# A two-layer hybrid decoder trunk on eight cores: the setup phase is dissolved into the pipeline

## The chip, the cores and the metric

One Trainium2 chip, eight cores, each with its own TensorE (PE), VectorE (DVE), ScalarE (ACT), GpSimd (POOL) and SyncE (SP). The 32 sequences are dealt out four to a core; all cores run the same program and exchange nothing. The metric is device time of the slowest core, in microseconds.

## The reference, cut to what matters

```python
D_MODEL = 1024; BATCH = 32; SEQ = 2048; DEPTH = 2; N_MEM = 256   # 8 HGRN2 heads of 128, 4 memory heads of 128
kv = layer_norm(mem, mem_ln_g, mem_ln_b) @ w_mem_kv              # keys and values of the memory, for both layers
mem_k, mem_v = kv[..., :512], kv[..., 512:]
for layer in range(2):
    z = x @ w_in[layer]                                          # 4 x 1024 mixer columns | 512 memory queries
    za, zb, zc, zg, zx = split(z)
    mix = hgrn2_mixer(za, zb, zc, zg, lb, norm_w) if layer == 0 else short_conv_mixer(za, zb, zc, zg, conv_w)
    xa = mem_cross_attn(zx, mem_k, mem_v)                        # softmax over 256 memory tokens, 4 heads
    y = concatenate([mix, xa]) @ w_out[layer]                    # 1536 -> 1024
    x = layer_norm(DN_ALPHA * x + y, ln_g[layer], ln_b[layer])
```

`hgrn2_mixer` is a gated linear recurrence (decay, scores and state per head, then a per-head RMS norm times `silu(zg)`); `short_conv_mixer` is `zb * conv3(zc * zh) * silu(zg)`, causal along the sequence.

## The kernel before

**Tiles and steps.** A core's 4 x 2048 tokens are cut into 16 blocks `sb` of 512 (`ST`). In each block layer 0 has eight *units* (one per HGRN2 head) and layer 1 eight units (one per 128 channels of the convolution). The program is one software pipeline of 146 steps s = 8 it + j (L428). In step s run unit u = s of layer 0, the second half of unit u - 1, unit v = s - 14 of layer 1, one head of one memory read (`memory_read`), and one 128-row tile of an output projection with residual and layer norm (`out_tile`). In steps 0 to 13 layer 1 has no unit, and in steps 0 to 9 there is no output tile; from step 18 on every step is full.

**Weights.** A step uses nine weight *parts* of 128x1024 (128 partitions): four of layer 0's unit, one of the memory query, four of layer 1's unit. SP loads each in bfloat16 from the DRAM tensor `winB` into a ring of 12 slots `wp` (`load_part`), after the projection that last used the slot. The output weights `wo` (two halves) are reloaded from `woutB` when the tiles change layer, twice in eight steps (`load_out`).

**Setup.** The inputs are float32. GpSimd first issues DMAs that cast DRAM to DRAM: `w_in` into `winB`, `w_out` into `woutB` (`cast_head`, `cast_reads`, `cast_out`; layer 0 ahead of the pipeline, layer 1 in steps 0 to 8), and `wkv` into SBUF. SP loads all norms and parameters (`sync_setup`), then eight blocks of 128 memory rows. Each block is normalised (`vector_setup`, `scalar_setup`, one `pow` on GpSimd), transposed on TensorE, and multiplied with `wkv` into the keys `KT` and values `VV` of all four sequences (`tensor_setup`). Every engine runs its setup ahead of its loop, and TensorE, ScalarE and VectorE also wait for all keys or values.

**Order in a step.** All five queues are written out by hand and run in order. TensorE fills the PSUM banks A to D in turn with projections (`project`, L323 to L328), and banks E to H with the rest; a bank must be drained before it is filled again. For unit u - 1 it does `unit_scores`, `unit_state`, `unit_out` (into bank H, tile "o") and `unit_square_sums` (bank H again). ScalarE squares "o" into `sqb`, copies it with the norm weight into `t1` (`unit_squares`), and one step later makes `rs` (`unit_rms`). VectorE multiplies `t1`, `rs` and the gate `gf` into the concatenated tile `cat` in step u + 2, between `unit_scan` and `unit_keys` (`unit_out`). `conv_product` (VectorE) drains bank `zc`; ScalarE's next step starts with `conv_tap2` and `conv_gate`, then `unit_forget`, `unit_query`, `unit_gate`. GpSimd does `gate`, `rstd` (a one-column `pow` that `normalise` waits for) and small copies, and issues the load of the next block of x (`load_x`, a casting DMA) at j = 0.

## Time and profile before

| what | us |
|---|---|
| median of 3 runs | 3487.36 |
| fastest of them | 3480.73 |
| the profiled execution | 3479.07 |
| its span (slowest core; the others 3462.6 to 3476.6) | 3478.0 |
| TensorE busy | 3114.9 (90%) |
| VectorE busy | 2267.1 (65%) |
| ScalarE busy | 1962.7 (56%) |
| GpSimd busy | 425.5 (12%) |

The page cuts the span into 40 slices of 87 us. TensorE's busy tenths read `0045778999999999999999999999999999999997`: nothing in the first two slices, a ramp over the next five, then 9 to the last. The DMA row reads `9729474466575656...`: full at the start, then near 6. A busy TensorE is not one at its peak, since matmuls overlap; so its waits and the granted clock are read beside it.

### The profile page before, as it was taken

To read this page: it belongs to the slowest core of one execution; us is meant where nothing else is said; L and a number is where in the kernel's file an instruction comes from. 1 tells how busy PE (TensorE), PEld (TensorE's weight loads), DVE (VectorE), ACT (ScalarE), POOL (GpSimd) and SP (SyncE) were. 2 spreads that over 40 slices of the span, in tenths; PEclk is the share of its full clock that TensorE was granted. 3 is DMA by queue.
4 is the path that set the end of the run, shared out by engine and by line. 5 is a ranking of instruction groups with operands and counts; after the bars stand their busy time and mean duration, and the time that the engine had idled before them with its cause. 6 is when DMAs were issued, how large, how long until landed. Compare 5 with 4: busy or idle time off the path is not lost.

```text
span 3478.0 us, 65027 instructions; the slowest of 8 cores (3462.6 to 3478.0 us)
## 1 busy us (share of the span) xinstructions
PE 3114.9 (90%) x19584; PEld 1625.8 (47%) x19584; DVE 2267.1 (65%) x4365; ACT 1962.7 (56%) x3051; POOL 425.5 (12%) x579
## 2 busy tenths in 40 slices
PE   0045778999999999999999999999999999999997
PEld 0022434555555555555555555555555555555443
DVE  0132556777777777777777777777777777777665
ACT  0023756666666666666666666656666666666533
POOL 1000000111111111111111111111111111111121
PEclk9977989999999999999999999999999999999999
DMA  9729474466575656565665656565556556555552
GB/s 139 96 72 134 122 146 131 140 183 195 166 206 174 192 187 187 165 177 178 189 192 171 193 185 191 180 196 169 167 184 186 186 178 193 183 180 171 188 181 89
DMA packets 245586, 586.25 MB, mean 169 GB/s; under 512 B 30592, under 2 KB 46976, under 8 KB 244352
## 3 DMA queue, kind: packets, MB, share of 16 engines
q1 hardware_dynamic: 227344, 538.04, 49.5%
q0 software_dynamic: 17904, 44.04, 10.1%
q8 instruction: 171, 2.80, 0.3%
q14 instruction: 167, 1.37, 0.1%
HBM read 558.91 MB, written 92.27 MB: 187 GB/s over the span
## 4 chain that ended last, share of the span: by engine, by line
PE 84%; SPq 4%; DVE 4%; issue 3%; ACT 3%; POOL 1%; another core or an unknown queue 1%; DVEq 0%; DMA 0%; ACTq 0%; POOLq 0%
PE pbA L327 13%; PE pbB L327 12%; PE pbC L327 12%; PE pbD L327 11%; PE pbB L406 5%; PE pbA L406 5%; PE pbC L406 4%; PE pbD L406 4%; SPq L989 2%; SPq L990 2%; PE pbE L390 2%; PE pbF L394 2%; PE pbB L337 2%; PE pbA L337 1%; PE pbC L337 1%
## 5 line engine op out<-in xcount | busy, mean ns | idle before, releaser
L912 POOL TENSOR_TENSOR lnmv<-lnmv,mhalf 128x1 f32<-128x1 f32 x128 | 183.1, 1430 | 1812.9 <-DVE lnmv L798 1812.9
L327 PE MATMUL pbA<-xTb,wp 128*128 128x512 bf16 x1152 | 273.5, 380 | 0.0
L327 PE MATMUL pbB<-xTb,wp 128*128 128x512 bf16 x1152 | 272.1, 379 | 0.0
L327 PE MATMUL pbC<-xTb,wp 128*128 128x512 bf16 x1152 | 272.1, 379 | 0.0
L327 PE MATMUL pbD<-xTb,wp 128*128 128x512 bf16 x1152 | 272.1, 379 | 0.0
L830 DVE TENSOR_TENSOR cat_c<-sg,cv 128x512 bf16<-128x512 f32 x128 | 88.6, 692 | 222.1 <-POOL sg L930 221.1
L327 PE MATMUL pbB<-xTa,wp 128*128 128x512 bf16 x896 | 213.3, 381 | 19.0 <-DMA wp<-winB 19.0
L327 PE MATMUL pbA<-xTa,wp 128*128 128x512 bf16 x912 | 222.6, 388 | 1.1 <-ACT VV L492 1.0
L327 PE MATMUL pbC<-xTa,wp 128*128 128x512 bf16 x912 | 219.8, 385 | 3.0 <-DMA wp<-winB 3.0
L730 DVE SCALAR_TENSOR_TENSOR W<-W,dg,pbG 128x128 f32<-128x128 f32 x480 | 164.5, 343 | 81.8 <-PE pbG L361 81.8
L930 POOL TENSOR_TENSOR sg<-zaf,sg 128x512 f32<-128x512 f32 x128 | 169.1, 1321 | 333.8 <-ACT sg L600 333.8
L806 DVE SCALAR_TENSOR_TENSOR xres<-xres,lnmv,lnb 128x1024 f32<-128x1024 f32 x128 | 164.4, 1284 | 65.9 <-POOL lnmv L912 65.3
L327 PE MATMUL pbD<-xTa,wp 128*128 128x512 bf16 x864 | 204.4, 379 | 0.0
L606 ACT ACTIVATE cv<-ub,convw 128x512 f32<-128x512 f32 x128 | 92.4, 722 | 190.3 <-DVE ub L814 190.3
L544 ACT ACTIVATE sqb<-pbH 128x512 bf16<-128x512 f32 x128 | 76.4, 597 | 213.4 <-PE pbH L371 211.2
L794 DVE BATCH_NORM_STATS2 lnst<-xres 128x6 f32<-128x512 f32 x256 | 177.7, 694 | 26.3
L288 PE MATMUL pp_tr<-ident,mtb 128*128 128x128 bf16 x64 | 8.0, 305 | 204.3 <-DVE mtb L674 204.3
L723 DVE TENSOR_SCALAR Ub<-W,dg 128x128 bf16<-128x128 f32 x512 | 145.2, 284 | 43.9 <-DVE W L730 3.7
L327 PEld LDWEIGHTS pbA<-xTb,wp 128*128 128x128 bf16 x1152 | 111.3, 98 | 126.5 <-issue 1.7
L327 PEld LDWEIGHTS pbD<-xTb,wp 128*128 128x128 bf16 x1152 | 110.9, 98 | 126.0
L327 PEld LDWEIGHTS pbC<-xTb,wp 128*128 128x128 bf16 x1152 | 110.9, 98 | 126.0
L600 ACT ACT_TABLE_LOAD x122 | 156.5, 1283 | 23.1 <-PE pbD L327 6.0
(183 smaller groups left out, 6526.4 us busy)
## 6 DMA issues: line engine op xcount, KB each, us to landing
wp<-winB SPq DMA_DIRECT2D x1152, 256.0 KB, 3.4
wo<-woutB SPq DMA_DIRECT2D x120, 768.0 KB, 6.1
xres<-x SPq DMA_DIRECT2D x128, 512.0 KB, 4.2
x<-xres SPq DMA_DIRECT2D x64, 512.0 KB, 4.3
y<-xres SPq DMA_DIRECT2D x64, 512.0 KB, 4.0
winB<-w_in POOLq DMA_DIRECT2D x18, 1024.0 KB, 77.3
xTa<-xt POOLq DMA_DIRECT2D x16, 1024.0 KB, 15.0
woutB<-w_out POOLq DMA_DIRECT2D x4, 1536.0 KB, 103.7
```

The lines of the kernel that those rows point to most:

```text
L327: mm = T.matmul(p[:], lhsT=wp[:, kc, :], rhs=xT[:, kc, :], start=(kc == 0), stop=(kc == 7))
L337: mm = T.matmul(p[:, cs], lhsT=xT[:, kc, cs], rhs=wp[:, kc, :], start=(kc == 0), stop=(kc == 7))
L406: mm = T.matmul(p[:], lhsT=rows[:, tt * 128:(tt + 1) * 128], rhs=k.wo[:, half, kc, :], start=(kc == 0), stop=(kc == 11))
L600: A.activation(out=k.sg[:], in_=k.psum("zs", v)[:], func=AF.Silu).then_inc(k.drain("zs", v), 1)
L606: A.activation(out=k.cv[:], in_=k.ub[:, 2:ST + 2], func=AF.Copy, scale=k.convw[:, 2, c:c + 1]).then_inc(S["cv0"], 1)
L723: V.tensor_scalar(out=k.Ub[:, cs], in0=W[:], scalar1=dg[:, 4 + c:5 + c], scalar2=None, op0=ALU.mult).then_inc(S["ub"], 1)
L730: V.scalar_tensor_tensor(out=W[:], in0=W[:], scalar=dg[:, 4 + c:5 + c], in1=ds[:, cs], op0=ALU.mult, op1=ALU.add).then_inc(S["state"] if c ...
L794: V.bn_stats(out=st[:, half, :], in_=xr[:, hs]).then_inc(S["lnst"], 1)
L806: V.scalar_tensor_tensor(out=xr[:], in0=xr[:], scalar=mv[:, 2:3], in1=k.lnb[l][:], op0=ALU.mult, op1=ALU.add).then_inc(S["lnout"], 1)
L830: V.tensor_tensor(out=k.cat("c", v), in0=k.sg[:], in1=k.cv[:], op=ALU.mult).then_inc(S["conv"], 1)
L912: P.tensor_tensor(out=mv[:, 2:3], in0=mv[:, 1:2], in1=k.mhalf[:], op=ALU.pow).then_inc(S["lnrstd"], 1)
L930: P.tensor_tensor(out=k.sg[:], in0=k.zaf[:], in1=k.sg[:], op=ALU.mult).then_inc(S["mgate"], 1)
```

## The change

There is no setup phase. (1) A weight part that is used for the first time (104 of them: 72 of `w_in`, 24 of `w_out`, 8 of `w_mem_kv`) is loaded by SP in float32 (512 KB) into a staging tile; GpSimd casts it into its `wp` slot (`cast`); SP writes the slot back to `winB`, `woutB` or `wkvB` (256 KB), from where later uses load it. The five staging tiles are `lng[1]`, `lnb[1]` and the three `xres` tiles; from step 9 on only the first two. (2) The keys and values are made in the pipeline: those of sequence 0 in steps 0 to 4, those of sequences 1 to 3 one part a step in it = 3, 7 and 11, from memory rows loaded two to eight steps earlier; `KT` and `VV` have two buffers, `mt` and `mtb` one. (3) `wp` has 9 slots instead of 12. (4) `unit_out` runs in step u + 1, behind `read_out` and ahead of `conv_product`, and reads "o" from PSUM; `t1` and its copy are gone, `unit_rms` comes one step earlier, the square sums go to bank G and ahead of the projection `zb`. (5) `load_x` is issued at j = 4; the output weights are stored in 2 KB rows.

```diff
-NPARTS = 12
+NPARTS = 9
+        early = sum(len(self.casts[s]) for s in range(8))
+        for f in range(len(self.first_use)):
+            t = f % 5 if f < early else f % 2
+    def memory_parts(self, s):
+        it, j = divmod(s, 8)
+        if it == 0 and 1 <= j <= 4:
+            return [("k", 0, j - 1), ("w", 0, j - 1)]
+        sq = (it + 1) // self.nsub
+        if it >= 1 and (it + 1) % self.nsub == 0 and sq < self.nseq:
+            return [("k", sq, j) if j < 4 else ("w", sq, j - 4)]
+        return []
+    def out_pieces(self, s):
+        if s in (2, 3):
+            return [("o", 0, s - 2)]
+        if 4 <= s < 9:
+            return [("o", 0, 2 * s - 6), ("o", 0, 2 * s - 5)]
+        if 10 <= s < 22:
+            return [("o", 1, s - 10)]
+        return []
+    k.stage = [k.lng[1], k.lnb[1]] + k.xres
@@ tensor_program
-        p, full = open_bank("H", "ss", u)
+        p, full = open_bank("G", "ss", u)
...
-        pe.wait_ge(S["conv" if l else "cat"], 8 * sb + 8)
+        pe.wait_ge(S["conv" if l else "drained_H"], 8 * sb + 8)
...
+        if k.memory_rows(s, 2):
+            memory_transposes(*k.memory_rows(s, 2))
+        for part in k.memory_parts(s):
+            if part[0] == "k":
+                memory_keys(part)
+            else:
+                memory_values(part)
...
-        if conv:
-            project((1, v, 1), k.xTb)
         if ends:
             unit_square_sums(u - 1)
         if conv:
+            project((1, v, 1), k.xTb)
             project((1, v, 2), k.xTb)
@@ scalar_program
-        A.activation(out=k.t1[:], in_=k.psum("o", u)[:], func=AF.Copy, scale=k.normw[:, 1:2]).then_inc(k.drain("o", u), 1)
...
+    memory_norm(0, 0)
+    memory_norm(0, 1)
     for s in range(k.nsteps):
...
-        if k.has_unit(u - 2):
-            unit_rms(u - 2)
...
             read_den(*read)
+        if k.has_unit(u - 1):
+            unit_rms(u - 1)
@@ vector_program
+    memory_stats(0, 0)
...
+    memory_shift(0, 0)
+    memory_affine(0, 0)
+    memory_stats(0, 1)
+    memory_shift(0, 1)
+    memory_affine(0, 1)
...
     def unit_out(u):
-        dve.wait_ge(*k.drained("o", u))
         dve.wait_ge(S["rs"], u + 1)
-        V.tensor_tensor(out=k.t1[:], in0=k.t1[:], in1=k.rs[:], op=ALU.mult).then_inc(S["t1"], 1)
+        V.tensor_tensor(out=k.rs[:], in0=k.rs[:], in1=k.gf[u % 2][:], op=ALU.mult).then_inc(S["rsg"], 1)
...
-        V.tensor_tensor(out=k.cat("h", u), in0=k.t1[:], in1=k.gf[u % 3][:], op=ALU.mult).then_inc(S["cat"], 1)
+        dve.wait_ge(S["sq"], u + 1)
+        V.scalar_tensor_tensor(out=k.cat("h", u), in0=k.psum("o", u)[:], scalar=k.normw[:, 0:1], in1=k.rs[:], op0=ALU.mult, op1=ALU.mult).then_inc(k.drain("o", u), 1)
@@ pool_program
+    def cast(part):
+        f, n = k.cast_no[part], k.part_no[part]
+        if n >= NPARTS:
+            old = k.part_list[n - NPARTS]
+            if old[0] != "o":
+                pool.wait_ge(*k.full(*projection(old)))
+            if old in k.cast_no:
+                pool.wait_ge(*k.written_back(old))
+        pool.wait_ge(S[f"stage{k.stage_of[f]}"], 16 * k.stage_turn[f])
+        P.tensor_copy(k.wp[n % NPARTS][:].rearrange("p k j -> p (k j)"), k.stage[k.stage_of[f]][:]).then_inc(S["recast"], 1)
+    def memory_affine(sq, mc):
+        n = 2 * sq + mc
+        pool.wait_ge(S["mnorm"], n + 1)
+        P.tensor_tensor(out=k.mt[:], in0=k.mt[:], in1=k.mlg[:], op=ALU.mult).then_inc(S["mscale"], 1)
...
+        P.tensor_tensor(out=k.mtb[:], in0=k.mt[:], in1=k.mlb[:], op=ALU.add).then_inc(S["mtb"], 1)
...
+        if s > 8:
+            for part in k.casts[s]:
+                cast(part)
+        if k.memory_rows(s, 2):
+            memory_affine(*k.memory_rows(s, 2))
-        if j == 0 and it + 1 < k.nsb:
+        if j == 4 and it + 1 < k.nsb:
             load_x(it + 1)
+        if s < 8:
+            for part in k.casts[s + 1]:
+                cast(part)
         if k.out_tile(s):
             rstd(k.out_tile(s))
@@ sync_program
+    def store_parts(upto):
+        while state["stored"] <= upto:
+            part = k.first_use[state["stored"]]
+            sp.wait_ge(S["recast"], state["stored"] + 1)
...
+        if part in k.cast_no:
+            f = k.cast_no[part]
+            if k.stage_before[f] is not None:
+                sp.wait_ge(S["recast"], k.stage_before[f] + 1)
+            Y.dma_start(out=k.stage[k.stage_of[f]][:], in_=weights_f32(k, part)).then_inc(S[f"stage{k.stage_of[f]}"], 16)
+            if f >= 3 and k.stage_before[f] is not None:
+                store_parts(k.stage_before[f])
+            return
...
+    load_memory(0, 0)
+    Y.dma_start(out=k.lbl[:], in_=k.lbl_d[:, :, :]).then_inc(S["lbl"], 16)
...
+    for part in k.parts(0)[:4]:
+        load_part(part)
+    Y.dma_start(out=k.mlg[:], in_=k.mg_d[0:1, :].partition_broadcast(128)).then_inc(S["affine"], 16)
+    Y.dma_start(out=k.mlb[:], in_=k.mb_d[0:1, :].partition_broadcast(128)).then_inc(S["affine"], 16)
+    load_memory(0, 1)
...
+        if s == 21:
+            sp.wait_ge(S["recast"], len(k.first_use))
+            load_norm(1)
```

`load_memory` waits until the block before has left `mt` (the semaphore `mtb`). How the order of instructions moves is shown at three places. First SP's queue from the program's start, before:

```order
L985 DMA mlg<-mem_ln_g 128x1024
L986 DMA mlb<-mem_ln_b 128x1024
L988 DMA lbl<-hgrn_lb_logits 128x16x1
L989 DMA convw<-conv_w 128x24x1
L990 DMA normw<-hgrn_norm_w 128x1
L993 DMA mt<-mem 128x1024 x8
L1004 DMA wp<-winB 128x1024 x48
```

and now (a load into `lng`, `lnb` or `xres` from a weight tensor is a staged first use, `winB<-wp` a write-back):

```order
L1174 DMA mt<-mem 128x1024
L1181 DMA lbl<-hgrn_lb_logits 128x16
L1183 DMA normw<-hgrn_norm_w 128x1
L1122 DMA lng<-w_in 128x1024
L1122 DMA lnb<-w_in 128x1024
L1122 DMA xres<-w_in 128x1024 x2
L1186 DMA mlg<-mem_ln_g 128x1024
L1187 DMA mlb<-mem_ln_b 128x1024
L1174 DMA mt<-mem 128x1024
L1122 DMA xres<-w_in 128x1024
L1122 DMA lng<-w_in 128x1024
L1111 DMA winB<-wp 128x1024
```

Eight memory loads became two, with the first four weights between them, and step 1's weights stand behind the second. Next GpSimd's queue at a step in which layer 1's weights are used for the first time, before (two steps):

```order
L925 COPY halo<-ub 128x2
L930 TENSOR_TENSOR sg<-zaf,sg 128x512
L917 MEMSET ub 128x2
L925 COPY halo<-ub 128x2
L930 TENSOR_TENSOR sg<-zaf,sg 128x512
```

and now (step 18: `gate`, `halo_in`, its six casts, the affine pair of a memory block, the `pow` of `rstd`, `halo_out`):

```order
L1026 TENSOR_TENSOR sg<-zaf,sg 128x512
L1013 MEMSET ub 128x2
L1038 CAST wp<-lng 128x1024
L1038 CAST wp<-lnb 128x1024
L1038 CAST wp<-lng 128x1024
L1038 CAST wp<-lnb 128x1024
L1038 CAST wp<-lng 128x1024
L1038 CAST wp<-lnb 128x1024
L1047 TENSOR_TENSOR mt<-mt,mlg 128x1024
L1050 TENSOR_TENSOR mtb<-mt,mlb 128x1024
L1008 TENSOR_TENSOR lnmv<-lnmv,mhalf 128x1
L1021 COPY halo<-ub 128x2
```

The `pow` that `normalise` waits for, and the affine pair that TensorE's transposes wait for, stand behind the casts. Last VectorE's queue in a full step, from `unit_scan` on, before (`t` is `t1`, `ub` the product of the convolution):

```order
L743 TENSOR_TENSOR Dt<-lf,rho 128x512
L745 COPY bcar<-lf 128x1
L746 TENSOR_TENSOR dg<-rho 128x4
L749 MEMSET rho 128x1
L768 TENSOR_TENSOR t<-t,rs 128x512
L774 TENSOR_TENSOR cat_h<-t,gf 128x512
L758 SCALAR_TENSOR_TENSOR ktb<-thf,En 128x512
L763 SCALAR_TENSOR_TENSOR qtb<-qf,lbp,Dt 128x512
```

```order
L806 SCALAR_TENSOR_TENSOR xres<-xres,lnmv,lnb 128x1024
L783 TENSOR_TENSOR cat_x<-pbE,rden 128x512
L814 TENSOR_TENSOR ub<-pbB,bcp 128x512
L820 SCALAR_TENSOR_TENSOR cv<-ub,convw,cv 128x512
```

and now, the same two places:

```order
L860 TENSOR_TENSOR Dt<-lf,rho 128x512
L862 COPY bcar<-lf 128x1
L863 TENSOR_TENSOR dg<-rho 128x4
L866 MEMSET rho 128x1
L875 SCALAR_TENSOR_TENSOR ktb<-thf,En 128x512
L880 SCALAR_TENSOR_TENSOR qtb<-qf,lbp,Dt 128x512
```

```order
L926 SCALAR_TENSOR_TENSOR xres<-xres,lnmv,lnb 128x1024
L902 TENSOR_TENSOR cat_x<-pbE,rden 128x512
L885 TENSOR_TENSOR rs<-rs,gf 128x512
L893 SCALAR_TENSOR_TENSOR cat_h<-pbH,normw,rs 128x512
L934 TENSOR_TENSOR ub<-pbC,bcp 128x512
```

The two operations of `unit_out` moved from ahead of `ktb` to ahead of `conv_product`, behind the residual and the norm.

## Rows read from the trace of the kernel before

**Rows 1.** Stretches: busy us (count) PE, PEld, DVE, ACT, POOL; granted clock; DMA; GB/s.

```profile
155.62:277.14 121.52, 52.21 (x256) 28.06 (x257) 40.69 (x77) 23.88 (x26) 9.21 (x17) 0.75 0.35 80
277.14:439.06 161.92, 102.80 (x728) 56.42 (x729) 71.19 (x170) 90.15 (x140) 2.44 (x4) 0.84 0.68 131
439.06:586.27 147.21, 116.29 (x788) 63.66 (x787) 87.91 (x185) 83.19 (x129) 7.55 (x9) 0.91 0.55 131
586.27:3200.00 2613.73, 2595.14 (x16571) 1361.84 (x16569) 1894.45 (x3670) 1651.71 (x2590) 345.02 (x453) 1.00 0.60 182
```

**Rows 2.** Timeline of SP's queue: start, us, what it issues.

```profile
86.56 69.02 SPq L990 DMA_DIRECT2D normw<-hgrn_norm_w  x1
155.62 74.21 SPq L993 DMA_DIRECT2D mt<-mem  x8
```

**Rows 3.** Timeline of PE: a key projection, and the first projections of steps 0, 5, 8.

```profile
183.14 1.03 PE L297 MATMUL pp_a<-memT,wkv 128*128 128x256 bf16 x8 [0.68 <-DVE KT L677]
277.14 1.89 PE L327 MATMUL pbA<-xTa,wp 128*128 128x512 bf16 x8 [1.03 <-ACT VV L492]
...
377.12 1.89 PE L327 MATMUL pbB<-xTa,wp 128*128 128x512 bf16 x8
...
423.60 2.24 PE L327 MATMUL pbA<-xTa,wp 128*128 128x512 bf16 x8
```

**Rows 4.** Waits of PE from 277 to 587 us: us in total, times, longest.

```profile
PE pbB L337 <- DMA wp<-winB: 10.2, 1, 10.2
```

**Rows 5.** DMA issues: line engine op xcount, KB each, median us to landing.

```profile
xres<-x SPq DMA_DIRECT2D x128, 512.0 KB, 4.2
...
mlb<-mem_ln_b SPq DMA_DIRECT2D x1, 512.0 KB, 27.1
```

**Rows 6.** Timeline of DVE in the setup: one memory block.

```profile
159.66 1.29 DVE L661 BATCH_NORM_STATS2 mstat<-mt 128x6 f32<-128x512 f32 x2 [1.75 <-DMA mt<-mem]
...
164.01 1.23 DVE L671 TENSOR_TENSOR mt<-mt,mlg 128x1024 f32<-128x1024 f32 x1 [1.51 <-ACT mt L485]
165.34 1.23 DVE L674 TENSOR_TENSOR mtb<-mt,mlb 128x1024 bf16<-128x1024 f32 x1
```

**Rows 7.** Stretch of 20 us about a reload of `wo`, columns as in group 1.

```profile
1564.00:1584.00 20.00, 20.00 (x106) 9.57 (x105) 14.81 (x26) 11.38 (x20) 3.04 (x4) 1.00 0.84 291
```

**Rows 8.** By line and form, POOL: busy us, mean ns of one | idle before, releaser.

```profile
L876 POOL CAST ones<-tmpf 128x128 bf16<-128x128 f32 x1 | 0.3, 279 | 0.0
L895 POOL TENSOR_TENSOR mmv<-mmv,mhalf 128x1 f32<-128x1 f32 x8 | 4.4, 550 | 238.7 <-DVE mmv L666 238.7
L930 POOL TENSOR_TENSOR sg<-zaf,sg 128x512 f32<-128x512 f32 x110 | 146.3, 1330 | 293.5 <-ACT sg L600 293.5
```

**Rows 9.** Timeline of a steady step: PE, ACT, DVE, POOL, each in order of time.

```profile
1508.21 1.89 PE L327 MATMUL pbB<-xTa,wp 128*128 128x512 bf16 x8
...
1515.85 1.89 PE L327 MATMUL pbB<-xTa,wp 128*128 128x512 bf16 x8
...
1520.60 1.89 PE L406 MATMUL pbD<-wo,cat_c 128*128 128x512 bf16 x8
...
1528.16 1.89 PE L327 MATMUL pbC<-xTb,wp 128*128 128x512 bf16 x8
...
1503.76 0.63 ACT L577 ACTIVATE rden<-rden 128x512 f32<-128x512 f32 x1
...
1511.92 0.60 ACT L509 ACTIVATE qf<-pbC 128x512 f32<-128x512 f32 x1 [1.09 <-PE pbC L327]
1514.10 0.60 ACT L514 ACTIVATE gf<-pbD 128x512 f32<-128x512 f32 x1 [1.58 <-PE pbD L327]
...
1502.76 1.28 DVE L803 SCALAR_TENSOR_TENSOR xres<-xres,lnmv,lng 128x1024 f32<-128x1024 f32 x1
...
1506.76 0.69 DVE L814 TENSOR_TENSOR ub<-pbD,bcp 128x512 f32<-128x512 f32 x1 [0.31 <-PE pbD L327]
...
1502.99 1.45 POOL L912 TENSOR_TENSOR lnmv<-lnmv,mhalf 128x1 f32<-128x1 f32 x1 [17.25 <-DVE lnmv L798]
...
1510.49 1.26 POOL L930 TENSOR_TENSOR sg<-zaf,sg 128x512 f32<-128x512 f32 x1 [2.67 <-ACT sg L600]
```

More of the change, by code:

```diff
@@ L92, in __init__ @@
         self.tile_of_step = {}
+        self.casts = {s: [] for s in range(self.nsteps)}
+        self.first_use = []
+        seen = set()
         for s in range(self.nsteps):
@@ L95, in __init__ @@
                 self.part_no[part] = len(self.part_no)
+                if weight_rows(part) not in seen:
+                    seen.add(weight_rows(part))
+                    self.casts[s].append(part)
+                    self.first_use.append(part)
             if self.memory_read(s):
@@ L137, in parts, with ready, written_back @@
             out += [(1, s - 14, a) for a in (0, 1, 2, 3)]
-        return out
+        return out + self.out_pieces(s)
+    def ready(self, part):
+        if part in self.cast_no:
+            return self.sem["recast"], self.cast_no[part] + 1
+        return self.sem[f"part{self.part_no[part] % NPARTS}"], 16 * self.loads_of[part]
+    def written_back(self, part):
+        return self.sem[f"back{self.part_no[part] % NPARTS}"], 16 * self.backs_of[part]
     def full(self, *name):
@@ L189, in constant_tiles, with weights_bf16, tiles @@
+def weights_bf16(k, part):
+    kind, l, row = weight_rows(part)
+    return k.woutB[l, row, :, :] if kind == "o" else k.wkvB[row, :, :] if kind == "kv" else k.winB[l, row, :, :]
+def tiles(k, es):
     k.ident = k.sb(es, "ident", [128, 128], BF16)
@@ L267, in projection @@
 def projection(part):
+    if part[0] in ("k", "w"):
+        return part
     l, u, a = part
@@ L619, in scalar_program @@
             unit_value(u)
-        if k.has_unit(u - 2):
-            unit_rms(u - 2)
+        if s == 0:
+            memory_columns(0, 0)
+        for part in k.memory_parts(s):
+            if part[0] == "k":
+                memory_keys(part)
+            else:
+                memory_values(part)
         if read:
@@ L946, in pool_program @@
         if k.out_tile(s):
             rstd(k.out_tile(s))
+        if k.memory_rows(s):
+            memory_rstd(*k.memory_rows(s))
         if k.has_unit(v):
             halo_out(v)
[L952 to L965 removed]
@@ L1002, in load_part @@
-        if n >= NPARTS:
-            sp.wait_ge(*k.full(*projection(k.part_list[n - NPARTS])))
-        Y.dma_start(out=k.wp[n % NPARTS][:].rearrange("p k j -> p (k j)"), in_=k.winB[part[0], part_row(part), :, :]).then_inc(S[f"part{n % NPARTS}"], 16)
+        if n >= NPARTS and k.part_list[n - NPARTS] in k.cast_no:
+            store_parts(k.cast_no[k.part_list[n - NPARTS]])
+        if part in k.cast_no:
[6 more added lines that the diff above has]
+            return
@@ L1006, in load_out @@
+        home = k.home[weight_rows(part)]
+        store_parts(k.cast_no[home])
+        sp.wait_ge(*k.written_back(home))
+        old = k.part_list[n - NPARTS]
+        if old[0] != "o":
+            sp.wait_ge(*k.full(*projection(old)))
+        if old in k.cast_no:
+            sp.wait_ge(*k.written_back(old))
+        Y.dma_start(out=k.wp[n % NPARTS][:].rearrange("p k j -> p (k j)"), in_=weights_bf16(k, part)).then_inc(S[f"part{n % NPARTS}"], 16)
     def load_out(l, sb, half):
-        sp.wait_ge(S[f"cast{18 + 2 * l + half}"], 16)
```

425 lines of the change are left out of this document (228 added, 197 removed).

## Prediction

> **What bounds the kernel now.** I read the table of stretches first [rows 1]. From 586 us on the run is one regime: TensorE is busy 2595.1 of 2613.7 us (99.3%) at the full granted clock, so there only work added to TensorE, or a wait on it, can lengthen the run. Before that TensorE has much time to spare: it is busy 52 of 121.5 us from 156 to 277 us, 103 of 162 us up to 439 us and 116 of 147 us up to 586 us, in all three at a mean granted clock below 1.00, and ahead of 156 us it has nothing to do. The reader should see that a sixth of the run, its first 586 us, is not paced by TensorE. What paces it: SP's row shows that its tiny parameter loads stand behind the weight-casting DMAs; the issue of `normw` alone holds SP for 69 us, and the first memory block is asked for only at 155.62 us [rows 2]. Then eight memory blocks are normalised and projected one after the other, and step 0's first projection starts at 277.14 us [rows 3]. From there TensorE waits at times for weight DMAs, once for 10.2 us [rows 4]. Where it does not, a step takes (423.60 - 377.12) / 3 = 15.5 us (steps 5 to 7) [rows 3]: the chain of one unit through the engines, not TensorE's own work, which is five projections of at most 1.89 us and little else.
>
> **The change part by part, against the profiled 3478.0 us.**
>
> *Start.* Everything before 277.14 us goes, and a shorter chain takes its place. VectorE and ScalarE have the two blocks of sequence 0 ahead of their first unit, with one `mt` tile, so the blocks follow each other. Block 0 needs `mlb`, which SP issues behind one memory block and four weight loads; before, it stood behind about as many bytes, was issued at 5.8 us and took 27.1 us [rows 5], so 33 us is the upper bound. The lower one is 17 us: 7 loads of 512 KB and the input tile, about 5.8 MB, at 346 GB/s (below). I take 25. The affine pair takes 2 x 1.23 us, then SP may load block 1 (4.2 us, as a residual tile of its size [rows 5]), and from its landing to ScalarE's part done it is 4.2 us, to `mtb` done 6.9 us [rows 6]. So ScalarE is free for unit 0 at 25 + 2.6 + 4.2 + 4.2 = 36 us. Before, it was needed one projection, 1.9 us [rows 3], after step 0's start, so this equals a start at 34 us: 243 us saved (235 to 251).
>
> *Steps 0 to 8.* They took 161.9 us [rows 1]. Now 52 weights more must come in float32 and go back in bfloat16, 0.786 MB each, with 4 MB of other loads: 45 MB. The busiest stretch of the steady part moved 291 GB/s at a DMA share of 0.84 [rows 7], so 346 GB/s at 1.0: 130 us, or 155 us at 291. GpSimd must cast 52 times 128x1024. No row has this size: a 128x128 cast takes 279 ns, eight of them 2.23 us; a 128x512 product reads as many values (2 x 512) in 1.33 us [rows 8]. I take 1.5 us, nearer the second, since a row of the first kind is mostly start-up; 78 us in all, so GpSimd alone sets nothing. The chain sets 9 x 15.5 = 140 us, or 134 without the `t` copy (0.7 us) that the change takes off it. But casts meet VectorE: GpSimd's one-column `pow` takes 550 ns in the setup [rows 8] and 1.45 us in a steady step, where it starts while VectorE does a product of two SBUF tiles (VectorE 1502.76 for 1.28 us; `pow` 1502.99 for 1.45 us) [rows 9]. So an operation of GpSimd that reads SBUF waits for a VectorE operation with two SBUF inputs, and I must expect the reverse. Five such operations (scan, `Dt`, `ktb`, `qtb`, `rs`x`gf`) lie on a unit's chain; if each finds a cast half done, a step gains 5 x 0.75 = 3.7 us and takes 19. Nine steps: 171 us, +9 (134 to 203, so -28 to +41).
> The Trainium skill ("SBUF — State Buffer", Who interferes with whom) says that the two share one port pair as an exclusive lock, held for the whole instruction, whoever starts first. By that rule the `pow` waited for the product, and the trace agrees; by it alone the sum would be that of rival (a), 52 us more.
>
> *Steps 9 to 15* (147.2 us [rows 1]): the DMA wait of 10.2 us [rows 4] belonged to the casting DMAs and goes: -10.
>
> *Steps 14 to 21.* Five or six casts a step now go through two staging tiles, ahead of `rstd` on GpSimd. Per step, counted from its first projection (1508.21 in the step shown [rows 9]): the gate ends 3.5 us in, two weights are staged by then, and each further pair costs a load of 4.2 us [rows 5] and 1.5 us a cast; the last convolution weight is ready 16 us in, and TensorE wants the one before it 20 us in (1528.16). Late next is `rstd` behind the last cast, at 17.5 to 19 us where it now starts 18 us in, and behind it `normalise` and `conv_product`. At step 21 SP also waits for the last cast, and loads `lng[1]` ahead of step 22's weights. Together +15 (0 to 45). Worse are the two blocks of sequence 1: in steps 18 and 21 their affine pair (2 x 2.66 us, twice a 512-column product [rows 8]) stands behind the step's casts and ends some 22 us in, while TensorE wants the block's transposes at 7.6 us (1515.85) [rows 9] and everything of the step behind them waits: 2 x 14 = +28 (14 to 32).
>
> *Memory inside the pipeline.* For sequences 1 to 3, 24 parts of eight 256-column matmuls, 1.03 us at the full clock [rows 3], fall where TensorE is 99.3% busy, so nothing hides them: 24.7 us, of which the tails overlap and to which 6 x 8 transposes add about as much. +25 (22 to 29). For the four blocks of sequences 2 and 3 GpSimd's affine pair has only the gate ahead of it and ends 9 us in, 1.5 after TensorE's wish: +6 (0 to 14).
>
> *Nine weight slots and `wo` in 2 KB rows.* A weight is now asked for when the same part of the step before has been used, nearly a step ahead, against 4.2 us to landing for twice its size [rows 5]: nothing. `wo` is asked for at its step's start, not half a step earlier: 3.1 MB and one weight at 346 GB/s are 10 us plus about 2, from 1.7 us before the step; the second half is wanted 12.4 us in (1520.60) [rows 9]. +6 over 30 reloads (0 to 30).
>
> *`unit_out` one step earlier, without `t`.* ScalarE loses one copy a step; VectorE keeps two operations of 0.69 us but does them just ahead of `conv_product`. Now `conv_product` starts at 1506.76 [rows 9]. The `rs` pair, as long as the `rden` pair (0.60 + 0.63 us), can follow it; `rden` ends at 1504.39, so `rs` is there at about 1505.9, `read_out` is over at 1506.4, and two operations and a hand-off later, at 1508.0, comes `conv_product`: 1.2 us late, less up to 0.8 us that VectorE gains by not doing `unit_out` ahead of `ktb`. What is late next is ScalarE's `cv`, `sg`, `thf`; it sits idle 1.09 us before `qf` and 1.58 us before `gf` [rows 9]. So 2.7 us of delay cost nothing: 0.
>
> *Sum.* 3478.0 - 243 + 9 - 10 + 15 + 28 + 25 + 6 + 6 = 3314 us. The median of the runs shown is 3487.36, 9.4 above the profiled span, so I forecast 3323 us.
>
> **The rivals.**
> (a) *Casts and two-input operations exclude each other fully.* If each of the five waits for a whole cast, 5 x 1.5 = 7.5 us, steps 0 to 8 take 23 us each: 207, +36. In steps 14 to 21 the casts (six of 1.5 us) add to VectorE's 17 us a step (1894.5 of 2613.7 us busy [rows 1], steps of 23.4), 26 where TensorE needs 23.4, less what GpSimd's waits for loads let through: 8 x 2 = +16. Together 3375 us. For it speaks the `pow` row; against it that GpSimd can be finished early in a step. Chance 0.15.
> (b) *The first steps are bound by the memory.* At the rate of the old steps 0 to 8 (131 GB/s at a share of 0.68 [rows 1], 193 at 1.0) the 45 MB take 233 us, 62 more than 171: 3385 us. Against it: that stretch was full of casting DMAs, which are gone. Chance 0.13.
> (c) *Two staging tiles starve steps 10 to 21.* If only one load is in flight, each of 48 casts costs 4.2 + 1.5 + 0.4 = 6.1 us, 293 us where those twelve steps have about 250: +43, 3366 us. Chance 0.08.
> (d) *The other side: `conv_product` is late in every step.* If `rs` comes later than I work out, each of 112 steps with a convolution grows by the delay above 2.7 us. At a delay of 4.2 us the gain is gone (1.5 x 112 = 168, against the 164 that 3323 lies below the median), above 4.8 us the kernel is over 2% slower (2.1 x 112 = 235: 3558 us). It would take a sum of squares that follows the last projection instead of preceding it. Chance 0.05.
> (e) *No friction at the start.* Steps at 15.5 us and an early `mlb`: 3323 - 8 - 31 - 15 = 3269 us. Chance 0.09.
>
> **How the numbers follow.** My forecast has 0.50, the rivals 0.15, 0.13, 0.08, 0.05 and 0.09. From 3255 to 3410 us are all but (d) and the cases in which several of (a), (b), (c) and a late `wo` meet. Faster by over 2% (about what a measurement can tell from no change) means below 3417.6 us: 0.88; within 2% 0.08, a mild (d) or two or three frictions together; slower by over 2% 0.04.
>
> **What would show it.** In the changed profile step 0's units begin near 34 us; step 9 begins near 205 and step 16 near 345 us; steps 18 and 21 show a wait of some 14 us for `mtb`; in the steady part TensorE stays above 99%; GpSimd casts take 1.3 to 2.2 us. I am wrong if TensorE shows a repeated wait in each steady step (for `conv_product`, `wo` or `ktok`), if steps 0 to 8 take over 203 us, or if the first unit starts after 45 us.

## The result, and the profile after

The changed kernel took 3333.57, 3338.08, 3339.40 and 3342.38 us (median 3339) against 3487.36 and 3480.73 us of the kernel before; runs in which one die took longer at a lower granted clock are left out, here and below. That is a ratio of 0.9582 with a 95% interval of 0.9555 to 0.9609, some 146 us less. The profiled execution took 3342.38 us with a span of 3341.1 us. The forecast was 3323 us: 16 us too little, inside its range of 3255 to 3410 us, but outside the measured interval (3323 / 3487.36 = 0.9529). Against the sum itself, which was made on spans, it is 27 us (3314 forecast, 3341 measured).

Where these 27 us lie is read from the stretches. The marks are the starts of TensorE's square sums of units 0, 9, 15, 22 and 127, one in each step. First the kernel before (columns as in [rows 1]):

```profile
301.70:471.80 170.10, 110.18 (x773) 59.98 (x774) 77.25 (x185) 93.88 (x146) 2.44 (x4) 0.83 0.70 135
471.80:602.60 130.80, 106.15 (x717) 58.00 (x718) 81.31 (x168) 77.28 (x122) 9.77 (x12) 0.93 0.48 136
602.60:766.20 163.60, 160.83 (x1039) 84.65 (x1038) 115.70 (x227) 105.37 (x166) 19.84 (x27) 1.00 0.51 155
766.20:3264.60 2498.40, 2478.76 (x15796) 1299.76 (x15795) 1813.98 (x3510) 1569.45 (x2459) 330.47 (x432) 1.00 0.60 182
```

and the same stretches after:

```profile
58.10:227.30 169.20, 134.58 (x846) 73.52 (x846) 91.76 (x186) 92.16 (x143) 48.87 (x44) 0.73 0.90 273
227.30:349.70 122.40, 104.82 (x708) 57.05 (x709) 87.04 (x167) 73.53 (x114) 29.77 (x29) 0.96 0.65 188
349.70:580.80 231.10, 173.42 (x1054) 89.35 (x1053) 129.51 (x236) 105.05 (x163) 62.98 (x64) 0.88 0.66 204
580.80:3125.70 2544.90, 2504.26 (x16116) 1320.43 (x16115) 1857.93 (x3530) 1519.19 (x2387) 349.20 (x445) 1.00 0.59 182
```

| stretch | before | after | change | forecast |
|---|---|---|---|---|
| to the square sums of unit 0 | 301.7 | 58.1 | -243.6 | -243 |
| nine steps | 170.1 | 169.2 | -0.9 | +9 |
| six steps | 130.8 | 122.4 | -8.4 | -10 |
| seven steps, to unit 22 | 163.6 | 231.1 | +67.5 | +43 |
| to unit 127 | 2498.4 | 2544.9 | +46.5 | +37 |
| rest | 213.4 | 215.4 | +2.0 | 0 |

The fourth line of this table is where the forecast fell short most. TensorE's waits there (engine, line, what it waited for: us in total, times, longest; 230 to 560 us; `mtb` is the normalised memory block that GpSimd's affine pair writes, `ktok` a copy of the unit's keys that VectorE makes):

```profile
PE pbE L397 <- POOL mtb L1050: 35.2, 2, 18.4
PE pbG L439 <- DVE ktok L825: 11.8, 7, 4.0
PE pbA L487 <- DMA wo<-woutB: 7.1, 1, 7.1
PE pbE L496 <- DVE cat_x L902: 5.1, 1, 5.1
```

The two long ones are the transposes of sequence 1's memory blocks, in steps 18 and 21. Step 18 on TensorE (its first projection, then the transposes) and on GpSimd:

```profile
378.76 1.89 PE L378 MATMUL pbC<-xTa,wp 128*128 128x512 bf16 x8 [1.00 <-DMA wp<-winB]
...
404.96 1.01 PE L397 MATMUL pbE<-ident,mtb 128*128 128x128 bf16 x8 [18.40 <-POOL mtb L1050]
```

```profile
383.54 1.04 POOL L1038 CAST wp<-lng 128x1024 bf16<-128x1024 f32 x1 [1.96 <-DMA lng<-w_in]
385.46 1.06 POOL L1038 CAST wp<-lnb 128x1024 bf16<-128x1024 f32 x1 [0.88 <-DMA lnb<-w_in]
389.23 1.04 POOL L1038 CAST wp<-lng 128x1024 bf16<-128x1024 f32 x1 [2.71 <-DMA lng<-w_in]
...
398.93 1.04 POOL L1038 CAST wp<-lnb 128x1024 bf16<-128x1024 f32 x1 [2.43 <-DMA lnb<-w_out]
399.94 2.34 POOL L1047 TENSOR_TENSOR mt<-mt,mlg 128x1024 f32<-128x1024 f32 x1
402.48 2.34 POOL L1050 TENSOR_TENSOR mtb<-mt,mlb 128x1024 bf16<-128x1024 f32 x1 [0.20 <-POOL mt L1047]
```

Each cast takes 1.04 us, less than the 1.5 assumed, but the casts stand 1.9 to 3.8 us apart: each pair waits for its two loads. The last ends 21.2 us into the step, the affine pair 26.1 us in.

In the steady part TensorE is busy 2504.26 of 2544.90 us (98.4%), 25.5 us more than before, and its waits from 560 to 3060 us are:

```profile
PE pbE L424 <- DVE xTb L818: 14.4, 12, 1.4
PE pbG L439 <- DVE ktok L825: 12.0, 8, 1.6
PE pbA L487 <- DMA wo<-woutB: 4.8, 5, 1.3
PE pbD L487 <- DMA wo<-woutB: 3.6, 3, 2.7
```

The first row was there before (once in eight steps); the other three, 20.4 us, are new. A wait for `mtb` is not among them.

### The profile page after: what moved, and what is told of

It reads as the page before. It is cut to its first block, busy times and chain, and to the rows that moved or that the text cites. A ratio compares the mean times of both kernels' runs of the same rounds, so it can differ in the third digit from the quotient of the medians.

```text
span 3341.1 us, 65708 instructions; the slowest of 8 cores (3315.1 to 3341.1 us)
## 1 busy us (share of the span) xinstructions
PE 3131.0 (94%) x19776; PEld 1640.1 (49%) x19776; DVE 2318.0 (69%) x4336; ACT 1889.7 (57%) x2947; POOL 558.3 (17%) x672
## 4 chain that ended last, share of the span: by engine, by line
PE 76%; DMA 10%; issue 4%; DVE 4%; ACT 3%; POOL 2%; SPq 1%; DVEq 0%; ACTq 0%; POOLq 0%
PE pbB L378 12%; PE pbA L378 11%; PE pbC L378 10%; PE pbD L378 9%; PE pbC L487 5%; PE pbD L487 5%; PE pbA L487 4%; PE pbB L487 4%; DMA wo<-woutB 3%; PE pbD L388 2%; DMA xres<-w_in 2%; DMA lnb<-w_in 2%; PE pbE L471 2%; PE pbF L475 2%; PE pbC L388 1%
## 5 line engine op out<-in xcount | busy, mean ns | idle before, releaser
L378 PE MATMUL pbB<-xTb,wp 128*128 128x512 bf16 x1224 | 289.1, 379 | 0.0
L378 PE MATMUL pbA<-xTa,wp 128*128 128x512 bf16 x936 | 230.9, 391 | 24.7 <-DMA xTa<-xt 24.7
L378 PE MATMUL pbB<-xTa,wp 128*128 128x512 bf16 x1000 | 241.9, 386 | 4.9 <-POOL wp L1038 4.4
L950 DVE TENSOR_TENSOR cat_c<-sg,cv 128x512 bf16<-128x512 f32 x128 | 100.1, 782 | 204.6 <-POOL sg L1026 203.6
L378 PE MATMUL pbC<-xTa,wp 128*128 128x512 bf16 x936 | 228.3, 388 | 4.5 <-POOL wp L1038 2.1
L840 DVE TENSOR_SCALAR Ub<-W,dg 128x128 bf16<-128x128 f32 x512 | 157.5, 308 | 43.6 <-DVE W L847 3.2
L378 PEld LDWEIGHTS pbB<-xTb,wp 128*128 128x128 bf16 x1224 | 118.3, 98 | 133.6 <-issue 0.2
L378 PE MATMUL pbD<-xTa,wp 128*128 128x512 bf16 x712 | 175.0, 390 | 5.3 <-POOL wp L1038 3.5
L940 DVE SCALAR_TENSOR_TENSOR cv<-ub,convw,cv 128x512 f32<-128x512 f32 x128 | 96.8, 756 | 103.9 <-ACT cv L705 103.9
```

The lines of the kernel that those rows point to most:

```text
L378: mm = T.matmul(p[:], lhsT=wp[:, kc, :], rhs=xT[:, kc, :], start=(kc == 0), stop=(kc == 7))
L840: V.tensor_scalar(out=k.Ub[:, cs], in0=W[:], scalar1=dg[:, 4 + c:5 + c], scalar2=None, op0=ALU.mult).then_inc(S["ub"], 1)
L940: V.scalar_tensor_tensor(out=k.cv[:], in0=k.ub[:, 1:ST + 1], scalar=k.convw[:, 1, c:c + 1], in1=k.cv[:], op0=ALU.mult, op1=ALU.add).then_i ...
L950: V.tensor_tensor(out=k.cat("c", v), in0=k.sg[:], in1=k.cv[:], op=ALU.mult).then_inc(S["conv"], 1)
```

## The experiments

Most runs are compared by four intervals between the starts of VectorE's scan of a unit (`unit_scan`, one a step), each mark the median over the eight cores of the profiled execution, rounded to 1 us; the last column is the median of the runs (us), which for short loads, short casts, statistics late and the last row is a single run.

| kernel | scan 0 at | 0 to 9 | 9 to 16 | 16 to 24 | 24 to 127 | time |
|---|---|---|---|---|---|---|
| before | 284 | 165 | 142 | 184 | 2452 | 3487 |
| changed | 42 | 162 | 138 | 248 | 2490 | 3339 |
| affine pair first | 42 | 160 | 138 | 232 | 2491 | 3321 |
| affine and rows first | 43 | 159 | 138 | 220 | 2492 | 3314 |
| wo early | 42 | 159 | 138 | 242 | 2488 | 3322 |
| x late | 42 | 156 | 138 | 250 | 2500 | 3351 |
| short loads | 42 | 153 | 139 | 234 | 2493 | 3325 |
| short casts | 43 | 156 | 135 | 240 | 2489 | 3322 |
| statistics late | 42 | 159 | 138 | 245 | 2488 | 3330 |
| all orders | 43 | 152 | 139 | 208 | 2485 | 3285 |
| before, `unit_out` alone | 282 | 159 | 137 | 183 | 2453 | 3474 |
| before, memory first | 222 | 167 | 138 | 184 | 2452 | 3417 |
| before, that and casts late | 156 | 246 | 138 | 184 | 2452 | 3430 |

### The affine pair ahead of the casts

```diff
-        if s > 8: (the step's casts)
         if k.memory_rows(s, 2):
             memory_affine(*k.memory_rows(s, 2))
+        if s > 8: (the step's casts)
```

> Undoes one place: GpSimd does the affine pair of a memory block ahead of the step's casts instead of behind them. Theory A (the place behind the casts is what costs steps 18 and 21 their 18.4 and 16.8 us of TensorE wait for mtb): the pair then begins behind the gate, 3.5 us into the step, and takes 4.9 us, against 7.8 us in at which TensorE wants the transposes, so each of the two waits falls to 0 to 2 us; the casts come 4.9 us later, which the convolution's weights bear. About 30 us less than the changed kernel (26 to 34), near 3311 us. Rival B (what holds those steps is the row of casts and loads as a whole, and TensorE will wait for a weight where it waited for mtb): waits for wp of over 5 us appear in steps 18 and 21, and less than 15 us are won, 3326 us or more.

Measured: 0.9527 of before (0.951 to 0.9544), 18 us less than the changed kernel, between the two expectations. No wait for `mtb` is left, and none of note for a weight (1.2 us for `wp`), so neither theory is the whole of it: TensorE now waits more for VectorE (ktok 21.1 us instead of 11.8). One row of VectorE's waits from 300 to 560 us nearly doubles and becomes its longest, and names the next cause; first the changed kernel, then this run:

```profile
DVE xres L911 <- DMA xres<-x: 19.2, 3, 7.8
```

```profile
DVE xres L911 <- DMA xres<-x: 36.2, 5, 10.1
```

The residual's rows are late. SP asks for them behind the step's staged loads, each of which waits for the cast of an earlier weight; with the casts 4.9 us later these loads are later too. In the changed kernel this stood in the shadow of the wait for `mtb`.

### The affine pair and the residual's rows first

```diff
         if k.out_tile(s - 2):
             store_rows(*k.out_tile(s - 2))
+        if tile and s > 9:
+            load_rows(*tile)
```

(and not behind the weights; with the edit above.)

> The changed kernel with the affine pair ahead of the casts and, besides, the residual's rows asked for ahead of the step's staged weights from step 10 on. Theory A (of the 35 us of waits that the first edit removed, 14 came back because VectorE then stood at `residual` for xres, which SP asks for behind loads that each wait for a cast: 7.8 us once, and what follows in its queue, ktok, cat and conv_product, late with it): the time from the scan of unit 16 to that of unit 24, 248 us in the changed kernel and 232 with the first edit, falls to 214 to 222, and the kernel to 3303 to 3311 us. Rival B (the loads and casts of first uses set those steps by themselves): it stays above 228, and the kernel within 3 us of the 3320 of the first edit.

Measured: 220 us from scan 16 to scan 24, and 0.9512 of before (0.9494 to 0.9531). VectorE no longer waits for xres to land. The interval is as theory A has it; the time, 3314, falls 3 us short of its band: TensorE now waits 10.2 us for wo in step 22 (8.0 in the run before) and 7.8 us for weights from `winB`.

### wo ahead of the convolution's weights

```diff
+        if reload: load_out(tile[0], tile[1], 0)
-        for part in parts[4:8]:
+        for part in parts[4:5]:
             load_part(part)
-        if reload: load_out(tile[0], tile[1], 0)
-        for part in parts[8:]:
-            load_part(part)
         if reload: load_out(tile[0], tile[1], 1)
+        for part in parts[5:]: load_part(part)
```

> The changed kernel with the two halves of wo asked for behind the step's first four weights and its memory query, ahead of the convolution's weights; nothing else. Theory A (wo is late because SP asks for it behind weights that wait for their slots): the waits for wo, 7.1 us in step 22 and 8.4 us over the later reloads, go to under 3 us in all, and the convolution's weights, a third of a step later, stay in time; 10 to 14 us less, near 3329 us. Rival B (the transfer itself is too slow, 3.1 MB beside a step's other traffic): the waits stay above 8 us in sum, and nothing is won.

Measured: no row of waits for wo is left from 230 us on, and the median marks are 11 us earlier at unit 127 (3069 instead of 3080): theory A. The time fell by 17 us (0.9527 of before, 0.9502 to 0.9553), but it is that of the slowest core, which in the changed kernel's profile lay 8 us over the median of its die; 11, from the medians over the cores, is the better figure.

### The load of x later

```diff
-        if j == 4 and it + 1 < k.nsb:
+        if j == 6 and it + 1 < k.nsb:
             load_x(it + 1)
```

> The load of the next block of x (2 MB) is issued at j = 6 instead of j = 4; nothing else. In the changed kernel eight of the first nine steps take 14.9 to 19.1 us (mean 17.1), and one, from the square sums of unit 3 to those of unit 4, takes 32.4 us at a DMA share of 0.97, with TensorE waiting for four casts. Theory A (that step is bound by the memory alone, and the x load, issued at 104.8 us, is 2 of its some 10 MB): 32.4 falls to 22 to 26 us, one or two later steps lengthen by 0 to 3, and the whole gains 5 to 10 us, 3331 to 3336 us. Rival B (the step is long because it has nine first uses, two staging rounds long, and each waits for the cast before it): the step keeps 30 us or more and the time does not move by more than 3 us.

The long step in the changed kernel, between TensorE's square sums on the profiled core (a row per step, columns as above); between VectorE's scans it is spread over two intervals:

```profile
74.20:91.10 16.90, 13.61 (x101) 8.38 (x102) 11.78 (x21) 9.55 (x15) 7.56 (x8) 0.75 0.99 317
91.10:110.20 19.10, 17.59 (x115) 9.85 (x116) 10.81 (x21) 11.01 (x18) 8.03 (x8) 0.76 1.01 303
110.20:142.60 32.40, 20.71 (x92) 10.07 (x91) 10.10 (x21) 11.50 (x18) 8.34 (x9) 0.59 0.97 253
142.60:161.00 18.40, 14.67 (x93) 7.74 (x92) 12.61 (x21) 11.48 (x18) 9.03 (x8) 0.79 1.01 319
```

Measured: scans 4 to 5 and 5 to 6, 24.3 and 23.3 us in the changed kernel, fall to 17.0 and 17.3, and 7 to 8 grows from 16.5 to 22.5: 6 us won, as theory A has it for that place. But the kernel did not gain: two runs took 3342 and 3360 us. From unit 24 on it lost 10 us, because the move holds for every block of x, and at j = 6 the 2 MB meet the reload of wo. TensorE's waits, 560 to 3100 us:

```profile
PE pbD L487 <- DMA wo<-woutB: 11.7, 5, 4.5
PE pbA L487 <- DMA wo<-woutB: 9.9, 5, 5.0
```

### Short loads and short casts

```diff
-Y.dma_start(out=k.stage[...][:], in_=weights_f32(k, part))
+cols = slice(0, D if k.stage_before[f] is None else D // 4)
+Y.dma_start(out=k.stage[...][:, cols], in_=weights_f32(k, part)[:, cols])
```

> Leaves out three quarters of each staged load but the first five (1024 of 4096 bytes a partition, the rest of the staging tile stays as it was, so most weights are wrong); casts, write-backs and waits stay. A first use then moves 0.39 MB instead of 0.79. Theory A (of the first nine steps only the long one is bound by the memory; in the others the chain of a unit through the engines, with TensorE at the lower clock part of the time, sets 17 us): the nine steps fall from 169 us to 150 to 157, nearly all of it in the one step of 32.4 us. Rival B (the memory sets all of them): they fall to 110 to 130 us. In steps 18 and 21 a shorter landing brings the last cast forward by 3 to 5 us, and the two waits for mtb, 35.2 us in sum, fall to 24 to 30.

Measured: 153 us from scan 0 to scan 9 instead of 162. The two long steps become 17.5 and 18.1 us; the others stay within 1.0 us of the changed kernel's. So the memory bounded one place of the nine steps, not all of them: theory A. The waits for `mtb` fall from 35.2 to 24.0 us, so the landing of the staged loads makes at least 11 us of them:

```profile
PE pbE L397 <- POOL mtb L1050: 24.0, 2, 13.9
```

```diff
-P.tensor_copy(k.wp[n % NPARTS][...], k.stage[k.stage_of[f]][:])
+cols = slice(0, D if n < NPARTS else D // 8)
+P.tensor_copy(k.wp[n % NPARTS][...][:, cols], k.stage[k.stage_of[f]][:, cols])
```

> Leaves out seven eighths of each cast but the first nine (128 of 1024 columns, so the slots keep most of an older weight and the result is not the reference's); loads, write-backs and waits stay. GpSimd holds SBUF 0.28 us a cast instead of 1.04. Theory A (casts and VectorE get in each other's way by well under a microsecond a step: in the first 230 us VectorE's operations of a unit took some 0.65 us longer than before): steps 0 to 8 change by less than 4 us, the product into cat_c in steps 15 to 22 falls from a mean of 1076 to about 700 ns, and the two waits for mtb fall by 2 to 4 us each since five casts are 0.76 us shorter. Rival B, rival (a) of the prediction (a VectorE operation of the unit's chain waits for a whole cast, five times a step): steps 0 to 8 fall by 15 to 36 us.

Measured: for the first nine steps a miss of both, 6 us where A had under 4 and B 15 to 36. The scans from 1 to 4 come 14.6, 14.2 and 13.5 us apart instead of 16.6, 16.8 and 16.8: the casts cost a step 2.0 to 3.3 us where nothing else binds. Most of that is given back in the next step, which waits for the memory anyway (30.7 instead of 24.3); to scan 9 it is 156 instead of 162 us. The waits for `mtb` hardly move (33.3 us, where A had 4 to 8 us less): the loads weigh more in them than the casts. That casts and VectorE get in each other's way shows in the product into `cat_c` from 300 to 560 us, as A has it (both inputs in SBUF; mean ns of one behind the comma), first in the changed kernel, then with short casts:

```profile
L950 DVE TENSOR_TENSOR cat_c<-sg,cv 128x512 bf16<-128x512 f32 x8 | 8.6, 1076 | 13.0 <-POOL sg L1026 13.0
```

```profile
L950 DVE TENSOR_TENSOR cat_c<-sg,cv 128x512 bf16<-128x512 f32 x9 | 6.3, 704 | 14.7 <-POOL sg L1026 14.7
```

The Trainium skill ("SBUF — State Buffer", Who interferes with whom) has this as an exclusive lock on the port pair that the two engines share. These rows agree: 372 ns less for an operation that is itself unchanged.

### The memory statistics behind `conv_product`

```diff
-        if k.memory_rows(s): memory_stats(*k.memory_rows(s))
         if k.has_unit(v):
             conv_product(v)
+        if k.memory_rows(s): memory_stats(*k.memory_rows(s))
```

> The changed kernel with a memory block's statistics behind `conv_product` instead of ahead of it. In the changed kernel TensorE waits 1.4 to 1.6 us for ktok in eight steps, 49, 50, 52, 53 and 81, 82, 84, 85. Theory A (the statistics, 2.2 us of VectorE, cause the first of each pair of waits; the second is caused by the norm on ScalarE, 1.23 us ahead of the next unit's `thf`): four of the eight waits go, four stay, some 6 us less. Rival B (the statistics cost the same wherever they stand in the step, since VectorE does the next unit's ktok in order): all eight stay.

Measured: all eight waits for ktok stay, but the first of each pair falls from 1.4 to 1.6 us to 0.5 to 0.7, and the intervals 47 to 53 and 80 to 85 become 1.9 us shorter each. The row of the steady part, 12.0 us in the changed kernel:

```profile
PE pbG L439 <- DVE ktok L825: 8.4, 8, 1.5
```

The count is that of rival B. Theory A has the cause of the first of each pair right for some 0.9 us of it and overstates it; the second of each pair stands at 1.5 us, as it says. That ScalarE's norm causes that one was not tried.

### All five orders

> The changed kernel with five edits of order, and no work added or left out: the affine pair ahead of the casts; the residual's rows asked for ahead of the staged weights from step 10 on; a memory block's statistics behind `conv_product` instead of ahead of it; wo ahead of the convolution's weights; the second block of x asked for at j = 6 of the first eight steps (later ones at j = 4). Theory A (each is a wait of its own): 21 us from the first (measured alone), 7 to 12 from the waits for xres, ktok and ub in steps 19 to 21, some 10 from the eight waits for ktok in the steps with memory rows, 10 to 14 from wo, 5 to 8 from x, in sum 53 to 65 less than the changed kernel: 3276 to 3288 us. Rival B (what is taken from one wait is handed to the next, since steps 16 to 21 are held by the weights' first uses as a whole, as the first edit alone gave back 14 of 35 us): steps 16 to 24 still take over 220 us, and less than 40 us are won, above 3300 us.

The edits are those shown above, that of x only for the first load (`j == (4 if it else 6)`). Measured: 3284.65 to 3286.26 us, 0.9422 of before (0.9397 to 0.9447): theory A, 54 us under the changed kernel and the fastest here. From scan 16 to scan 24 it takes 208 us, 40 less than the changed kernel and still 24 more than before. Nothing of the computation differs, so these 54 us of the changed kernel were waits made by the order of queues.

### `unit_out` alone

The diff is that of part 4 of the change, put into the kernel before.

> The kernel before with part 4 of the change alone: `unit_out` one step earlier, without the copy `t`, the square sums in bank G and ahead of `zb`, `gf` with two tiles. Theory A (`conv_product` some 1.2 us later, inside a slack of 2.7 us): within 6 us of before, 3476 to 3488 us; in the first steps, where a unit's chain sets the pace, a step is 0.5 to 1 us shorter. Rival D (`conv_product` comes later than ScalarE's slack in every step): each of 112 steps grows by 0.5 us or more, 3540 us or more, with a wait of TensorE that recurs in every step.

Measured: 0.9968 of before (0.9953 to 0.9982), 11 us less, a little more than theory A. From scan 16 on every interval equals the one before to 1 us (183 and 2453 against 184 and 2452), so `conv_product` is not late by more than the slack. The gain lies ahead of that, where the chain of a unit sets the step: 159 instead of 165 and 137 instead of 142 us.

### Only the order of the start

In short, by the names of what is loaded (the layer norms' and the convolution's parameters come in step 4):

```diff
+    load_memory(0)
+    (lbl, mlg, mlb)
+    for i in range(1, 2 * k.nseq): load_memory(i)
+    (normw)
-    (lng, lnb, mlg, mlb, lbl, convw, normw, then the memory blocks)
```

> The kernel before, with SP's first loads in another order and nothing of the setup dissolved: the memory blocks, the four small head parameters and the memory norm come first, `normw` behind the eight blocks, and the convolution's and the layer norms' parameters (the convolution's laid out by the host so that each partition reads one row) in step 4. Theory A (the start had two costs of about the same size: 155 us in which the first memory block was not asked for, because SP stood at the tiny loads, and 121.5 us for eight blocks in a row): the first block is normalised from about 30 us on, step 0 begins near 150 to 160 us instead of 277, and 110 to 130 us of the 243 are had by the order alone, near 3365 us. Rival B (the casting DMAs issued at 3 to 10 us hold whatever is asked for next, in whatever order): the memory blocks land late, step 0 begins after 215 us, and less than 60 us are had.

Measured: scan 0 at 222 us, 0.9799 of before (0.9773 to 0.9825), some 67 us won: close to theory B. In the first 100 us casting DMAs (the software queue) take 86.6% of the DMA engines, and a memory block lands a median of 49.4 us after its issue, where a residual tile of its size took 4.2 [rows 5]:

```profile
q0 software_dynamic: 1506, 10.39, 86.6%
...
mt<-mem SPq DMA_DIRECT2D x5, 512.0 KB, 49.4
```

The Trainium skill ("DMA: Bandwidth & Descriptors", Issuing engines are not separate DMA queues) says that transfers of all issuing engines run on the same 16 DMA engines and interleave; these rows show what that costs here. The next run, again in short, issues most of those casting DMAs later:

```diff
     (wkv, x)
-    (all casting DMAs of layer 0)
+    (those of heads 0 and 1; the others behind the last memory block's pow)
```

> The run with the memory blocks first in SP's queue (3417 us, step 0's scan at 222 us), and of GpSimd's eleven early casting DMAs only those of two heads, of wkv and of x stay early; the other eight are issued when the statistics of the last memory block are done. Theory A (what still held the memory blocks in that run, each landing 10 to 30 us after the one before was free, is the casting DMAs in flight): the eight blocks run closer together and step 0's scan comes at 130 to 170 us; units 2 to 5 then wait for their weights, so of the 50 to 90 us some 30 are given back, near 3370 us (3350 to 3390). Rival B (the blocks are held by the chain of one block after the other through the engines, or the weights come later by as much as the blocks come earlier): 3405 us or more.

Measured: the start moves to 156 us, as theory A says, and nothing is won by it (3430 us): the interval from scan 0 to scan 9 grows from 167 to 246 us, with TensorE waiting for weights (0 to 560 us):

```profile
PE pbC L327 <- DMA wp<-winB: 35.9, 2, 18.9
PE pbB L327 <- DMA wp<-winB: 26.0, 1, 26.0
PE pbD L337 <- DMA wp<-winB: 25.0, 1, 25.0
PE pbA L327 <- DMA wp<-winB: 17.2, 2, 11.4
```

So rival B's second clause holds. Whoever comes first in bulk, blocks or weights, makes the other late. The changed kernel loads both in the order of need, a part at a time, and has scan 9 at 204 us, where these runs have 389 and 402.

## Why the prediction was right or wrong, step by step

*Start: right*, 243.6 us against 243. Step 0's first projection is at 24.73 us, and unit 0's square sums at 58.1 stand as far behind an equivalent start of 33.5 us (58.1 - (301.7 - 277.14)) as before; 34 was forecast. The path is the forecast one too: VectorE gets `mlb` at 24.95 us (25 was taken), and ScalarE is free for unit 0 at 35.51 us (36). That the setup's price was contention and not only its place in SP's queue, as the prediction told it, the two runs on the old start show.

*Steps 0 to 8: 10 us too much, and the parts were off both ways.* -0.9 us against +9: step 9's first projection is at 193.6 us, where 205 was forecast. The casts' friction was put at 3.7 us a step; where the memory leaves it visible it is 2.0 to 3.3. Instead, one step of 32.4 us came, in which x and the layer norm's parameters are loaded beside the weights at a DMA share of 0.97; the forecast had spread its 45 MB evenly over the steps, at 346 GB/s, where the steps with a share near 1.0 moved 253 to 319. Rival (b) is thus true of one place. Rival (a) is not: a VectorE operation does not meet a whole cast five times a step. That nine steps with the casts in them take no longer than nine without has a reason which the prediction passed over. Its "once for 10.2 us" is not the longest wait for a weight in the kernel before; this one, in step 3, is:

```profile
PE pbB L327 <- DMA wp<-winB: 19.0, 1, 19.0
```

From scan 2 to scan 3 that kernel took 40 us, the changed one 17. The 10 us too much in these steps hide as much of the 24.5 us too little in steps 14 to 21; that is luck.

*Steps 9 to 15: the number right, its reason on one core only*, -8.4 against -10. The wait of 10.2 us [rows 4] is one of the compared core; on the seven others TensorE waits there 0 to 4.8 us for a weight. By the medians over the cores the interval from scan 9 to scan 16 falls by 4 us (142 to 138), and `unit_out` alone, with the casting DMAs as they were, brings it to 137.

*Steps 14 to 21: wrong, and the larger part of the miss*, +67.5 against +15 and +28. Here two steps of the prediction failed. First, a load of 4.2 us, from the residual tiles of the steady part [rows 5], was used for loads that run beside others. From 378 to 405 us (step 18) the DMA issues read (KB each, median us to landing):

```profile
lnb<-w_in SPq DMA_DIRECT2D x2, 512.0 KB, 6.0
lng<-w_in SPq DMA_DIRECT2D x2, 512.0 KB, 4.7
winB<-wp SPq DMA_DIRECT2D x4, 256.0 KB, 5.4
```

So the affine pair ended 26.1 us in and not 22, and the two waits were 35.2 us and not 28, outside the 14 to 32 given. Rival (c), 6.1 us a cast, is further off than the sum: the five gaps between the six casts of step 18 are 15.4 us, 3.1 each. Second, what is late behind the casts was looked for on GpSimd alone (`rstd`), and not on SP: the residual's rows stand behind the staged loads there, and VectorE waited for them up to 7.8 us, with ktok, `conv_product` and the next step's transposes of x behind them. Taking both away gives 28 us of 64 back (248 to 220 us between scans 16 and 24). After the long wait TensorE also ran at a lower clock, which the sum left out: the first projection behind it in step 18 took 3.62 us where others take 1.89, and the stretch's granted clock was 0.88 against 1.00 before.

The 3.62 us in its row, behind the transposes:

```profile
405.76 3.62 PE L378 MATMUL pbC<-xTb,wp 128*128 128x512 bf16 x8
```

Of the 24 us that the version with all five orders still pays in these steps the runs do not say which wait is whose. VectorE waits 10.0 us there for the result of `rstd`, which the prediction named as late behind the casts, up to 4.4 us at once (2.6 us in all in the changed kernel); how much of that reaches TensorE is not shown.

*Memory inside the pipeline: right*, 25.5 us more of TensorE's time against +25 (rows of the two last stretches).

*The affine pair of sequences 2 and 3: wrong in kind.* No wait for `mtb` at all, against +6, but eight waits for ktok of 1.4 to 1.6 us, 12.0 us, of which the place of the statistics made 3.6 in the run that moved it (8.4 left). The prediction gave these steps a price for GpSimd and none for VectorE and ScalarE, which do a block's statistics and norm one and two steps ahead.

*wo: right*, 8.4 us in the steady part against +6; its 7.1 us in step 22 the prediction had in the +15, made by `lng[1]` and the last casts ahead of it. The run with wo early leaves these ahead and has no such wait, so it was the convolution's weights.

*Nine slots: right*; TensorE waits for no `wp` in the steady part. *`unit_out`: right from step 16 on*, where the price was 0; the 11 us ahead of it were counted in part, as the copy of 0.7 us that leaves the chain. Rival (d) is thus not true, and (e) neither, since the first steps have the friction that it leaves out and `mlb` came no earlier than forecast.

*From the span to the median:* 9.4 us were added, the difference in the kernel before, though 3487.36 is the higher of its two times. The changed kernel's profiled execution was the slowest of its four, and its median lies 3 us under it. This luck hid some 11 of the 27 us.

*What the signs showed:* the first unit came as said, and no wait recurs in every steady step. The waits in steps 18 and 21 were 18.4 and 16.8 us, not 14; steps 9 and 16 began at 193.6 and 334.2 us, both 11 us early; TensorE's share in the steady part is 98.4% and not above 99%, and a lone cast took 1.04 us where 1.3 was the least. None of the three signs of being wrong showed.

## What to carry to other kernels

Before a wait is priced by when its own producer ends, follow the queue that issues the next loads: a load that waits for a buffer holds every load behind it, also those of engines that have nothing to do with it, and when the first wait is taken away the second one shows (35 us removed, 18 gained). Take a transfer's landing time from a stretch as busy as the one it is to run in. And what stands in front of a pipeline is best dissolved in the order of first use, since moving the memory blocks ahead won 67 us of the start's 244, and moving the weights behind them won nothing more.
